# Spreading the inverse softmax sums over channels: ScalarE copies and 128-column transposes for 64-column products

## The chip, the cores and the metric

One core of a Trainium2 chip runs the whole program in one launch. The metric is the device time in microseconds (us). A time is the median of several runs; beside it stands one profiled execution, from which all rows below come.

## The reference, cut to what matters

Two decoder layers serve a prompt of 1024 tokens and a sample group of 8 sequences with 4 new tokens each, with the same weights, all in fp32. In each layer one projection gives the queries, keys and values of two mixers; both mixers are attentions, their outputs are normed, joined and projected, and a SwiGLU block follows. For the prompt, the change touches the division of each attention's output by its softmax sum:

```python
p = jnp.exp(s - m)
den = jnp.sum(p, axis=-1, keepdims=True)
if sink is not None:
    den = den + jnp.exp(sink - m)
...
o = jnp.einsum('nbhgij,nbjhd->nbhgid', p, v2.astype(jnp.float32)) / den
```

There are 8 heads of 64 channels in each mixer. Mixer a (three dilations, which the kernel folds into one causal attention with a mask) has no sink; mixer b (a window of 128) has one sink per head.

## The kernel before, in words

Five engines run one instruction queue each, written out by hand, and meet through semaphores. Every queue is worked in order. SBUF holds the activations transposed: channels on the 128 partitions, tokens along the free axis. Heads go in pairs: two heads of 64 channels fill the partitions, so each mixer has 4 pairs, p = 0 to 3.

A layer has a projection stage, an attention stage, an output projection and a SwiGLU stage; at `meet` all engines wait for each other. The attention stage is a pipeline over 64 steps d: for pair p, query tile i of 128 tokens, and mixer m ("a" and "b" in turn). In step d TensorE does, in this order, the scores of step d+2 (`score`, L1427), the product of probabilities and values of step d-1 (`mix`, L1452), the second half of the scores where there are more than four key tiles, and the transposes of the probabilities of step d, first head (`turn_probs`, L1438), then second head. VectorE masks the scores and takes their minimum (L1065) and copies the product out of PSUM into `xm` (L1071). ScalarE does the exponentials of step d+1 (`softmax`, L755; the accumulated sum lands in a column of `sum_p`) and copies the transposed probabilities out of PSUM (`keep_probs`, L765). ScalarE's order in a step is: softmax of head 0, turns, copies of head 0, softmax of head 1, turns, copies of head 1.

The turns are the second thread of the stage. The sample group's attention, and what is spread below, is a list of 148 turns, and a table `FILL` says how many of them each half of a step takes up, the same number on all three engines. TensorE takes the first half's turns between `score` and `mix`, and the second half's between the `turn_probs` of the two heads. All turns share PSUM banks 6 and 7: `s_filled` counts banks that TensorE has filled, `s_read` the banks that were emptied.

The spread, which the change rewrites, divides the outputs of a pair of heads by their sums. The sums lie with queries on the partitions (one column of `sum_p` for each step and head, 32 for a pair); the outputs lie with channels on the partitions and queries along the free axis. So a column has to be turned into a row and repeated over 64 partitions. It takes five turns:

- Turn 0: ScalarE takes two exponentials for the sinks (L795); VectorE adds them (L1128) and takes the reciprocal of the 32 columns into `inv_p` (L1130).
- Turns 1 to 4, q = 0 to 3 (mixer a, tokens 0 to 511, then 512 to 1023; then mixer b): TensorE fills a bank, and VectorE multiplies 512 columns of `xm` by it (L1136). For each of the four query tiles and both heads TensorE multiplies a column of `inv_p`, broadcast to 64 columns, with the identity (L1501): 8 products for a bank, and each leaves two records in the trace. Before the first, TensorE waits for the reciprocal (`sums_ready`); at each bank it waits for the bank to be empty. Such a wait of TensorE's stands alone, with an instruction that adds to a counter behind it (`waits_alone`).

With the schedule's numbers worked out, the turns of the first three spreads fall as follows in each layer (turn 0 always one half step ahead of the first turn 1, or beside it):

| pair | ahead of `mix` | between the two `turn_probs` |
|---|---|---|
| 0 | turns 1, 2 (step 28) | turns 3, 4 (step 28) |
| 1 | turn 3 (step 43) | turns 1, 2 (step 42); turn 4 (step 43) |
| 2 | turn 2 (step 57); turn 4 (step 58) | turns 0, 1 (step 56); turn 3 (step 57) |

Pair 3 comes behind the last step: its spread has nothing beside it, and `meet` follows.

Of the kernel before, what the change touches and what calls it, by code (L numbers as in the profile page):

```python
# [20 lines left out]
ACT = mybir.ActivationFunctionType  # L21
# [4 lines left out]
P = 128  # L26
# [3 lines left out]
QT = SEQ // P  # L30
# [6 lines left out]
HD = 64  # L37
HA, HB, KVB = 8, 8, 2
NP = HA // 2
# [65 lines left out]
def trunk(nc, x_prompt, x_sample, cache_a, cache_b, attn_norm, w_in, q_norm_a, k_norm_a, q_norm_b,  # L105
# [5 lines left out]
    with ExitStack() as ctx:  # L111
        ctx.enter_context(nc.allow_non_contiguous_dma(reason="small gains are laid on partitions"))

        def tensor(scope, name, shape, dt=F32):
            return scope.enter_context(nc.sbuf_tensor(name, shape, dt))
# [41 lines left out]
        sum_p = tensor(mixer, "sum_p", [P, NP * 4 * QT])  # L157
        min_first = tensor(mixer, "min_first", [P, 4])
        sink_p = tensor(mixer, "sink_p", [P, 2, QT])
        inv_p = tensor(mixer, "inv_p", [P, 4 * QT])  # L160

        pairs = ExitStack()
        h_hi = tensor(pairs, "h_hi", [P, DC, T], F32R)
# [29 lines left out]
        v_far = tensor(attend, "v_far", [NFAR + TS, 4, WA])  # L193
        v_last = tensor(attend, "v_last", [P, P])
        v_new_b = tensor(attend, "v_new_b", [TS, P])
        attend.close()
        mixer.close()

# [93 lines left out]
        mix_kept = Signal("mix_kept", ND)  # L292
        sink_exped = Signal("sink_exped", 2 * NP)
        sums_ready = Signal("sums_ready", 2 * NP)
        normed = Signal("normed", 4 * NP)

        def probs_of(d, hh):
            p, m, i = DSTEPS[d]
# [352 lines left out]
        def _(act):  # L651
# [43 lines left out]
            with act.Fori(0, DEPTH) as l:  # L695
# [96 lines left out]
                def spread(p):  # L792
                    act.wait_ge(exped.sem, exped.at(l, 32 * p + 32))
                    for hh in range(2):
                        nc.scalar.activation(sink_p[:, hh, :], min_p[:, 32 * p + 2 + hh:32 * p + 32:4], ACT.Exp,  # L795
                                             bias=sinks[:, p + NP * hh:p + NP * hh + 1]).then_inc(sink_exped.sem, 1)

                def sample():
                    for pr in range(NP):
                        keep_near(0, pr)  # L800
                        yield
                        yield
                    yield
                    for b in range(NB):
                        yield
                        yield
                        yield
                        if b + 1 < NB:
                            for pr in range(NP):
                                keep_near(b + 1, pr)  # L810
                                if pr == 0:
                                    exps(b)
                                yield
                                if pr == 0:
                                    exps_b()
                                yield
                        else:
                            exps(b)
                            exps_b()
                            yield  # L820
                            yield
                            yield
                            yield
                        n = use_turned(b, 0)
                        nc.scalar.activation(pt_s[:, 0:4, :].rearrange("p c (r k) -> p c r k", r=NP),
                                             ps[:, sample_bank(n), :].rearrange("p (c r k) -> p c r k", c=4, r=NP
                                                                                )[:, :, :, 0:2 * TS],
                                             ACT.Copy).then_inc(s_read[n % 2].sem, 1)
                        yield
                        yield  # L830
                        yield
                        n = use_mixed(b)
                        nc.scalar.activation(rows_s[:], ps[:, sample_bank(n), :], ACT.Copy).then_inc(s_read[n % 2].sem, 1)
                        yield
                        yield
                        if b in SPREAD_AFTER:
                            spread(SPREAD_AFTER[b])
                            yield
                            yield
                            yield  # L840
                            yield
                            yield

                beside = sample()
                for d in range(-2, ND + 1):
# [10 lines left out]
                    if 0 <= d < ND:  # L856
                        keep_probs(d, 1)
                next(beside, None)
                spread(NP - 1)
                meet(act, l, 0)  # L860

                for k in (1, 2):
# [59 lines left out]
        def _(dve):  # L922
# [43 lines left out]
            with dve.Fori(0, DEPTH) as l:  # L966
# [158 lines left out]
                def spread(p):  # L1125
# [1 line left out]
                    window = sum_p[:, 32 * p:32 * p + 32].rearrange("p (i m h) -> p m h i", m=2, h=2)[:, 1]  # L1127
                    nc.vector.tensor_tensor(window, window, sink_p[:], ALU.add).then_inc(sums_ready.sem, 1)  # L1128
                    dve.wait_ge(sums_ready.sem, sums_ready.at(l, 2 * p + 1))
                    nc.vector.reciprocal(inv_p[:], sum_p[:, 32 * p:32 * p + 32]).then_inc(sums_ready.sem, 1)  # L1130
                    yield
                    dve.wait_ge(mix_kept.sem, mix_kept.at(l, 16 * p + 16))
                    for q in range(4):
# [161 lines left out]
        def _(pe):  # L1295
# [33 lines left out]
            with pe.Fori(0, DEPTH) as l:  # L1329
# [161 lines left out]
                    mm.then_inc(s_filled.sem, 1)  # L1491

                def spread(p):
                    pe.wait_ge(sums_ready.sem, sums_ready.at(l, 2 * p + 2))
                    pe.sem_inc(waits_alone, 1)
                    for q in range(4):
                        bank = sample_bank(use_spread(p, q))
                        for i in range(4):
                            for hh in range(2):
                                at = 4 * (4 * (q % 2) + i) + 2 * (q // 2) + hh  # L1500
                                mm = pe.matmul(ps[hh * HD:(hh + 1) * HD, bank, i * P:(i + 1) * P],  # L1501
                                               inv_p[:, at:at + 1].broadcast_to((P, HD)), ident[:],
                                               start=True, stop=True)
                        mm.then_inc(s_filled.sem, 1)
                        yield

# [201 lines left out]
```

## Time and profile before

| | us |
|---|---|
| median of 3 runs (3083.42 to 3084.25) | 3083.45 |
| the profiled execution, its own time | 3081.73 |
| its span, first to last instruction | 3080.1 |
| TensorE matmuls busy (94% of the span) | 2887.1 |
| VectorE busy (39%) | 1189.6 |
| ScalarE busy (27%) | 825.4 |
| GpSimd busy (16%) | 507.9 |

Engines are named PE (TensorE matmul), PEld (TensorE weight load, which overlaps the matmuls), DVE (VectorE), ACT (ScalarE), POOL (GpSimd). L1501 is a line of the kernel. `ps<-ident,p_a` names what is written and read; `128*64 128x64` is the form of the array in use and the tile. In a timeline row the first number is the start in us from the span's start, the second how long the (merged) instructions took; in brackets stands how long the engine had been idle and what released it. "issue" means that nothing in the profile explains the idle time. The granted clock (PEclk) is TensorE's, 1.00 for 2.4 GHz and 0.50 for 1.2 GHz.

### The profile page before, as it was taken

What the parts mean: (1) busy time and instruction counts of PE and PEld (TensorE: products, weight loads), DVE (VectorE), ACT (ScalarE), POOL (GpSimd) and SP (SyncE); (2) the same over time, 40 slices, a digit from 0 to 9 for tenths busy, and PEclk for the clock granted to TensorE, in tenths of its full rate; (3) what the DMA queues carried; (4) which work ended last, traced back from release to release, by engine and by line L of the source; (5) the groups of instructions that cost most, each with busy time, mean ns of one, the idle gap of its engine ahead of it and who ended that gap; (6) DMA issues with size and microseconds to landing.
All of it is one profiled execution on the core that took longest, in us unless ns stands there. A gap on an engine that the chain in (4) does not pass through costs nothing.

```text
span 3080.1 us, 52475 instructions
## 1 busy us (share of the span) xinstructions
PE 2887.1 (94%) x19546; PEld 2666.2 (87%) x19546; DVE 1189.6 (39%) x2524; ACT 825.4 (27%) x1612; POOL 507.9 (16%) x211
## 2 busy tenths in 40 slices
PE   4999999969899999999969999997889999999998
PEld 4999666569899999999959996665879999999998
DVE  5444555442422222223254445554442222223223
ACT  2111556531211121111031126565221111111110
POOL 1222000012211121112022210000221211122110
PEclk6999999979899999999989999998889999999999
DMA  4121453121455545411021224431245454444111
GB/s 157 43 62 49 117 150 101 51 91 62 166 187 184 179 152 178 151 41 45 9 93 49 55 60 142 128 99 40 91 139 171 152 178 151 151 158 158 41 41 56
DMA packets 182635, 333.36 MB, mean 108 GB/s; under 512 B 30481, under 2 KB 142097, under 8 KB 179665
## 3 DMA queue, kind: packets, MB, share of 16 engines
q1 hardware_dynamic: 171632, 195.20, 20.2%
q0 software_dynamic: 2816, 135.99, 13.3%
q8 instruction: 91, 1.49, 0.2%
q10 hardware_dynamic: 8032, 0.17, 0.2%
q14 instruction: 64, 0.52, 0.1%
HBM read 309.08 MB, written 157.94 MB: 152 GB/s over the span
## 4 chain that ended last, share of the span: by engine, by line
PE 90%; DVE 4%; issue 2%; ACT 2%; DMA 1%; DVEq 0%; ACTq 0%; SPq 0%
PE ps L404 68%; PE ps L1438 4%; PE ps L1452 3%; PE ps L1427 3%; PE ps L1348 2%; PE ps L1501 1%; PE ps L1358 1%; PE ps L1489 1%; PE ps L1470 1%; DVE g_lo L960 1%; DVE t_buf L945 1%; PE ps L1313 1%; DVE hf L945 1%; PE ps L1477 1%; DMA kt_all<-in_x_prompt_dram 1%
## 5 line engine op out<-in xcount | busy, mean ns | idle before, releaser
L404 PE MATMUL ps<-g_hi,f_hi 128*128 128x352 f32 x2496 | 815.6, 327 | 32.7 <-DVE g_lo L960 32.7
L404 PE MATMUL ps<-g_hi,f_lo 128*128 128x352 f32 x2496 | 811.3, 325 | 0.0
L404 PE MATMUL ps<-g_lo,f_hi 128*128 128x352 f32 x2496 | 810.0, 325 | 0.0
L404 PEld LDWEIGHTS ps<-g_hi,f_hi 128*128 128x128 f32 x2496 | 475.1, 190 | 38.2 <-DVE g_lo L960 38.2
L629 POOL TENSOR_TENSOR f_lo<-f_raw,f_hi 128x2048 fp32r<-128x2048 f32 x66 | 303.9, 4618 | 1195.8 <-ACT f_hi L877 1195.8
L404 PEld LDWEIGHTS ps<-g_hi,f_lo 128*128 128x128 f32 x2496 | 475.9, 191 | 0.0
L404 PEld LDWEIGHTS ps<-g_lo,f_hi 128*128 128x128 f32 x2496 | 475.6, 191 | 0.0
L1271 DVE TENSOR_TENSOR silu<-silu,ps 128x352 f32<-128x352 f32 x132 | 68.8, 521 | 820.0 <-ACT silu L899 820.0
L1281 DVE TENSOR_TENSOR xm<-xm,ps 128x352 f32<-128x352 f32 x528 | 271.0, 520 | 199.6 <-PE ps L404 199.6
L404 PE MATMUL ps<-a_hi,f_hi 128*128 128x352 f32 x1056 | 340.6, 323 | 0.0
L404 PE MATMUL ps<-a_hi,f_lo 128*128 128x352 f32 x1056 | 338.4, 320 | 0.0
L404 PE MATMUL ps<-a_lo,f_hi 128*128 128x352 f32 x1056 | 338.2, 320 | 0.0
L404 PE MATMUL ps<-h_hi,w_hi 128*128 128x352 f32 x864 | 288.5, 334 | 14.6 <-DVE h_lo L960 14.6
L404 PE MATMUL ps<-h_lo,w_hi 128*128 128x352 f32 x864 | 279.7, 324 | 0.0
L404 PE MATMUL ps<-h_hi,w_lo 128*128 128x352 f32 x864 | 278.9, 323 | 0.0
L899 ACT ACTIVATE silu<-ps 128x352 f32<-128x352 f32 x132 | 61.3, 465 | 653.4 <-PE ps L404 653.2
L404 PEld LDWEIGHTS ps<-a_hi,f_lo 128*128 128x128 f32 x1056 | 198.4, 188 | 0.0
L404 PEld LDWEIGHTS ps<-a_hi,f_hi 128*128 128x128 f32 x1056 | 198.1, 188 | 0.0
L404 PEld LDWEIGHTS ps<-a_lo,f_hi 128*128 128x128 f32 x1056 | 197.9, 187 | 0.0
L765 ACT ACTIVATE pt<-ps 128x512 f32<-128x512 f32 (+3 forms) x320 | 133.8, 438 | 218.0 <-PE ps L1438 217.3
L404 PEld LDWEIGHTS ps<-h_hi,w_hi 128*128 128x128 f32 x864 | 163.4, 189 | 19.1 <-DVE h_lo L960 17.4
L404 PEld LDWEIGHTS ps<-h_hi,w_lo 128*128 128x128 f32 x864 | 164.1, 190 | 0.0
(166 smaller groups left out, 3360.7 us busy)
## 6 DMA issues: line engine op xcount, KB each, us to landing
out_dram<-in_cache_a_dram POOLq DMA_DIRECT2D x16, 8176.0 KB, 27.2
f_raw<-in_w_gate_up_dram SPq DMA_DIRECT2D x44, 1024.0 KB, 6.3
f_raw<-in_w_down_dram SPq DMA_DIRECT2D x22, 1024.0 KB, 4.9
k_near<-in_cache_a_dram SPq DMA_DIRECT2D x16, 1024.0 KB
v_near<-in_cache_a_dram SPq DMA_DIRECT2D x16, 1024.0 KB
w_raw<-in_w_in_dram SPq DMA_DIRECT2D x28, 512.0 KB, 3.9
k_far<-in_cache_a_dram SPq DMA_DIRECT2D x16, 768.0 KB
v_far<-in_cache_a_dram SPq DMA_DIRECT2D x16, 768.0 KB
```

Source lines behind the costliest of these rows:

```text
L404: mm = pe.matmul(out, left(a, c), right(b, c), start=(start and c == 0 and k == 0), stop=(stop and c == n - 1 and k == 2))
L629: nc.gpsimd.tensor_tensor(f_lo[j][:], f_raw[j % 2][:], f_hi[j][:].bitcast(F32), ALU.subtract).then_inc(f_split.sem, 1)
L765: nc.scalar.activation(pt[:, g % 4, 0:(b - a) * P], ps[:, 3 + g % 2, 0:(b - a) * P], ACT.Copy).then_inc(pt_ready.sem, 1)
L899: nc.scalar.activation(silu[:, k % 2, :], ps[:, 2 * (k % 2), 0:W], ACT.Silu).then_inc(silued.sem, 1)
L945: nc.vector.tensor_tensor(acc[:, 0:T], acc[:, 0:T], sq[:, 0:T], ALU.add).then_inc(sq_added.sem, 1)
L960: nc.vector.tensor_tensor(lo[:, first + c - 1, :], hf[(c - 1) % 2][:], hi[:, first + c - 1, :].bitcast(F32), ALU.subtract).then_inc(lo_rea ...
L1271: nc.vector.tensor_tensor(silu[:, k % 2, :], silu[:, k % 2, :], ps[:, 2 * (k % 2) + 1, 0:W], ALU.mult).then_inc(gated.sem, 1)
L1281: nc.vector.tensor_tensor(xs, xs, ps[:, 4 + (n * DC + d) % 4, 0:W], ALU.add).then_inc(ffn_added.sem, 1)
L1348: mm = pe.matmul(ps[0:rows_of(t), bank, 2 * t:2 * t + 2], t_buf[1][:, t * P:t * P + rows_of(t)], blocks[:], start=True, stop=True)
L1427: pe.matmul(ps[:, k % 3, 0:w], xm[half, p + (NP if m == "b" else 0), i * P:(i + 1) * P], kt_all[half, 1 + p if m == "a" else 0, first:firs ...
L1438: mm = pe.transpose(ps[:, 3 + g % 2, (c - a) * P:(c - a + 1) * P], probs_of(d, hh)[:, c * P:(c + 1) * P], ident[:])
L1452: mm = pe.matmul(ps[half, 5, 0:P], v_all[:, 1 + p if m == "a" else 0, tiles[c], half], pt[:, g % 4, (c % 4) * P:(c % 4 + 1) * P], start=(c ...
```

## The change

`inv_p` becomes 128 x 8 x 128 and moves to the attention stage's memory. VectorE writes the reciprocal over `sum_p`. In turn 1 ScalarE waits for it (`sums_ready`) and copies the inverses of mixer a into `inv_p`, each repeated over 64 channels: one activation of 128x1024 from a broadcast input. In turn 3 it waits until TensorE has filled the bank of q = 1, and does the same for mixer b into the same tile. TensorE waits in each turn for the copy that it needs (`inv_wide`), and fills a bank with four transposes of 128 columns instead of eight products of 64 columns. The turns keep their places.

```diff
--- before.py
+++ after.py
@@ -157,7 +157,6 @@
         sum_p = tensor(mixer, "sum_p", [P, NP * 4 * QT])
         min_first = tensor(mixer, "min_first", [P, 4])
         sink_p = tensor(mixer, "sink_p", [P, 2, QT])
-        inv_p = tensor(mixer, "inv_p", [P, 4 * QT])
 
         pairs = ExitStack()
         h_hi = tensor(pairs, "h_hi", [P, DC, T], F32R)
@@ -193,6 +192,7 @@
         v_far = tensor(attend, "v_far", [NFAR + TS, 4, WA])
         v_last = tensor(attend, "v_last", [P, P])
         v_new_b = tensor(attend, "v_new_b", [TS, P])
+        inv_p = tensor(attend, "inv_p", [P, QT, P])
         attend.close()
         mixer.close()
 
@@ -292,7 +292,7 @@
         mix_kept = Signal("mix_kept", ND)
         sink_exped = Signal("sink_exped", 2 * NP)
         sums_ready = Signal("sums_ready", 2 * NP)
-        normed = Signal("normed", 4 * NP)
+        inv_wide = Signal("inv_wide", 2 * NP)
 
         def probs_of(d, hh):
             p, m, i = DSTEPS[d]
@@ -794,6 +794,17 @@
                     for hh in range(2):
                         nc.scalar.activation(sink_p[:, hh, :], min_p[:, 32 * p + 2 + hh:32 * p + 32:4], ACT.Exp,
                                              bias=sinks[:, p + NP * hh:p + NP * hh + 1]).then_inc(sink_exped.sem, 1)
+                    yield
+                    act.wait_ge(sums_ready.sem, sums_ready.at(l, 2 * p + 2))
+                    inverse = sum_p[:, 32 * p:32 * p + 32].rearrange("p (i m h o) -> p m i h o", m=2, h=2, o=1)
+                    for m in range(2):
+                        if m == 1:
+                            act.wait_ge(s_filled.sem, s_filled.at(l, use_spread(p, 1) + 1))
+                        nc.scalar.activation(inv_p[:].rearrange("p i (h d) -> p i h d", h=2),
+                                             inverse[:, m].broadcast_to((P, QT, 2, HD)), ACT.Copy
+                                             ).then_inc(inv_wide.sem, 1)
+                        yield
+                        yield
 
                 def sample():
                     for pr in range(NP):
@@ -834,12 +845,7 @@
                         yield
                         yield
                         if b in SPREAD_AFTER:
-                            spread(SPREAD_AFTER[b])
-                            yield
-                            yield
-                            yield
-                            yield
-                            yield
+                            yield from spread(SPREAD_AFTER[b])
 
                 beside = sample()
                 for d in range(-2, ND + 1):
@@ -856,7 +862,8 @@
                     if 0 <= d < ND:
                         keep_probs(d, 1)
                 next(beside, None)
-                spread(NP - 1)
+                for _ in spread(NP - 1):
+                    pass
                 meet(act, l, 0)
 
                 for k in (1, 2):
@@ -1127,7 +1134,7 @@
                     window = sum_p[:, 32 * p:32 * p + 32].rearrange("p (i m h) -> p m h i", m=2, h=2)[:, 1]
                     nc.vector.tensor_tensor(window, window, sink_p[:], ALU.add).then_inc(sums_ready.sem, 1)
                     dve.wait_ge(sums_ready.sem, sums_ready.at(l, 2 * p + 1))
-                    nc.vector.reciprocal(inv_p[:], sum_p[:, 32 * p:32 * p + 32]).then_inc(sums_ready.sem, 1)
+                    nc.vector.reciprocal(sum_p[:, 32 * p:32 * p + 32], sum_p[:, 32 * p:32 * p + 32]).then_inc(sums_ready.sem, 1)
                     yield
                     dve.wait_ge(mix_kept.sem, mix_kept.at(l, 16 * p + 16))
                     for q in range(4):
@@ -1491,16 +1498,13 @@
                     mm.then_inc(s_filled.sem, 1)
 
                 def spread(p):
-                    pe.wait_ge(sums_ready.sem, sums_ready.at(l, 2 * p + 2))
-                    pe.sem_inc(waits_alone, 1)
                     for q in range(4):
                         bank = sample_bank(use_spread(p, q))
+                        pe.wait_ge(inv_wide.sem, inv_wide.at(l, 2 * p + q // 2 + 1))
+                        pe.sem_inc(waits_alone, 1)
                         for i in range(4):
-                            for hh in range(2):
-                                at = 4 * (4 * (q % 2) + i) + 2 * (q // 2) + hh
-                                mm = pe.matmul(ps[hh * HD:(hh + 1) * HD, bank, i * P:(i + 1) * P],
-                                               inv_p[:, at:at + 1].broadcast_to((P, HD)), ident[:],
-                                               start=True, stop=True)
+                            mm = pe.transpose(ps[:, bank, i * P:(i + 1) * P],
+                                              inv_p[:, 4 * (q % 2) + i, :], ident[:])
                         mm.then_inc(s_filled.sem, 1)
                         yield
```

## Rows read from the trace of the kernel before

**Rows 1.** Both attention stages: length, busy PE, PEld, DVE, ACT, POOL, clock, DMA.
```profile
327.50:632.00 304.50, 282.61 (x2526) 185.11 (x2524) 156.83 (x584) 178.22 (x513) 0.00 (x0) 0.97 0.37 106
1842.90:2147.50 304.60, 283.16 (x2520) 185.02 (x2520) 155.75 (x581) 177.11 (x511) 0.00 (x0) 0.96 0.36 105
```

**Rows 2.** Waits in the first attention stage: total us, times, longest us.
```profile
PE ps L1501 <- DVE inv_p L1130: 5.1, 3, 2.5
```

**Rows 3.** Groups: a ScalarE activation of 128x1024 from a broadcast input.
```profile
L711 ACT ACTIVATE t_buf<-head_means 128x1024 f32<-128x1024 f32 x26 | 27.6, 1060 | 131.9 <-DVE head_means L996 131.9
```

**Rows 4.** Timeline (start us, us, engine, line): eight transposes, at either clock.
```profile
464.26 0.86 PEld L1438 LDWEIGHTS ps<-ident,p_a 128*128 128x128 f32 x8 [0.17 <-issue]
...
617.74 1.57 PEld L1438 LDWEIGHTS ps<-ident,p_a 128*128 128x128 f32 x8 [0.33 <-issue]
```

**Rows 5.** Timeline: a ScalarE result and the TensorE work that waits for it alone.
```profile
612.65 0.60 ACT L833 ACTIVATE rows_s<-ps 128x512 f32<-128x512 f32 x1 [0.21 <-PE ps L1574]
613.51 0.30 PEld L1582 LDWEIGHTS ps<-pt_s,v_last 128*128 128x128 f32 x2 [1.84 <-issue]
```

**Rows 6.** Timeline around the spread of pair 0, layer 0.
```profile
449.43 1.75 PEld L1501 LDWEIGHTS ps<-ident,inv_p 128*64 128x64 f32 x32 [2.32 <-issue]
451.12 0.50 PEld L1452 LDWEIGHTS ps<-pt,v_all 128*64 128x64 f32 x8
454.81 0.20 ACT L755 ACTIVATION_READ_ACCUMULATOR p_b<-p_b,min_p 128x1 f32 x1
455.67 0.75 PEld L1438 LDWEIGHTS ps<-ident,p_a 128*128 128x128 f32 x7 [0.17 <-issue]
```

**Rows 7.** Timeline around the spread of pair 1, layer 0.
```profile
515.47 0.20 ACT L755 ACTIVATION_READ_ACCUMULATOR p_b<-p_b,min_p 128x1 f32 x1
516.33 0.64 PEld L1438 LDWEIGHTS ps<-ident,p_a 128*128 128x128 f32 x6 [0.17 <-issue]
518.58 1.34 PEld L1452 LDWEIGHTS ps<-pt,v_all 128*64 128x64 f32 x24
518.77 0.20 ACT L755 ACTIVATION_READ_ACCUMULATOR p_a<-p_a,min_p 128x1 f32 x1
520.47 0.85 PEld L1501 LDWEIGHTS ps<-ident,inv_p 128*64 128x64 f32 x16 [0.17 <-issue]
```

**Rows 8.** Timeline around the spread of pair 2, layer 0.
```profile
582.77 0.35 DVE L1130 RECIPROCAL inv_p<-sum_p 128x32 f32<-128x32 f32 x1
583.39 1.03 PEld L1501 LDWEIGHTS ps<-ident,inv_p 128*64 128x64 f32 x16 [2.67 <-issue]
584.76 0.93 PEld L1438 LDWEIGHTS ps<-ident,p_a 128*128 128x128 f32 x5 [0.33 <-issue]
588.12 1.12 PEld L1452 LDWEIGHTS ps<-pt,v_all 128*64 128x64 f32 x20
590.81 0.20 PEld L1438 LDWEIGHTS ps<-ident,p_b 128*128 128x128 f32 x2 [0.17 <-issue]
591.06 0.19 ACT L755 ACTIVATION_READ_ACCUMULATOR p_a<-p_a,min_p 128x1 f32 x1
```

**Rows 9.** Timeline around the spread of pair 3, at the stage's end.
```profile
627.21 1.75 PEld L1501 LDWEIGHTS ps<-ident,inv_p 128*64 128x64 f32 x32 [1.33 <-issue]
628.37 0.69 DVE L1136 TENSOR_TENSOR xm<-xm,ps 128x512 f32<-128x512 f32 x1 [1.43 <-PE ps L1501]
631.21 0.69 DVE L1136 TENSOR_TENSOR xm<-xm,ps 128x512 f32<-128x512 f32 x1 [0.19 <-PE ps L1501]
```

**Rows 10.** Short stretches, columns as in Rows 1 (clock before the DMA share).
```profile
580.00:585.00 5.00, 2.53 (x26) 1.81 (x23) 1.57 (x7) 1.64 (x6) 0.00 (x0) 0.91 0.87 280
585.00:590.00 5.00, 5.00 (x51) 3.68 (x52) 2.43 (x7) 1.73 (x5) 0.00 (x0) 0.75 0.44 105
617.70:621.60 3.90, 3.88 (x18) 3.06 (x16) 0.29 (x1) 2.27 (x5) 0.00 (x0) 0.50 0.00 0
621.60:622.00 0.40, 0.00 (x0) 0.00 (x0) 0.00 (x0) 0.32 (x1) 0.00 (x0) 0.99 0.00 0
```

## Prediction

> **What bounds the kernel now.** The table of time shows TensorE busy for 94% of the span, but that is a mean over stages, and the change lies in the two attention stages alone. So I read first the windows of these stages: in each of the two, 304.5 us long, TensorE is busy for 282.6 and ScalarE for 178 [rows 1]. The two agree within a few tenths, so one layer is worked out and doubled. The reader should see that TensorE sets the pace, and that ScalarE is idle for four tenths of the stage. This invites the thought that work moved from the one to the other is work saved. The waits speak otherwise: already now TensorE stood three times, for up to 2.5 us, with the spread products behind the reciprocal [rows 2]. TensorE works its queue in order, so whatever the spread waits for, `mix` and `turn_probs` behind it wait too. Hence the third view, the timeline around each spread: who is ready when, in which queue order.
>
> **The prices.** A copy of 128x1024 from a broadcast input took ScalarE 1.06 [rows 3]; there are two for a pair. Eight transposes of 128x128 took TensorE 0.86 at the full clock and 1.57 at half [rows 4], so a bank of four costs 0.43, or 0.79. From the end of a ScalarE result to TensorE's next work behind a wait of this kind passed 0.26 (613.25 to 613.51) [rows 5]. Of the products that go, two banks (32 records of weight loads) took 1.75 [rows 6] and one bank 0.85 [rows 7]: TensorE saves 0.42 to 0.44 a bank. Between a 128*64 product and a 128*128 transpose TensorE shows a gap of 0.17, and 0.33 at half clock [rows 6, 8]: transposes beside `turn_probs` lose these gaps, ahead of `mix` they gain one. From the reciprocal's end to TensorE passed 0.27 (583.12 to 583.39) [rows 8]. That ScalarE takes up the copy the moment the reciprocal is there is assumed; a lag would only add.
>
> At nothing I cost the in-place reciprocal (same 128x32), the new place of `inv_p`, and the waits at the second bank of a copy, which is already there; a wait with its counter stands before each bank now, and the 32 records still ran in 1.75 without a gap [rows 6]. The DMA queues lose and gain no instruction; SyncE's key and value loads hang on the count of filled banks and shift with it. VectorE's multiplies start when their bank is full; behind them stand copies and masks that follow TensorE by a step and shift with it.
>
> **The walk, layer 0.** The copy stands in ScalarE's queue behind the softmax of its half step, and that softmax behind the copies of the transposes that TensorE has just made. So TensorE can't have the inverses early: ScalarE must first finish what TensorE gave it.
>
> *Pair 0.* The reciprocal ends at 449.16 (449.43 less 0.27). Copy to 450.22, TensorE at 450.48, eight transposes to 451.35, gap, `mix` at 451.52 for 451.12 [rows 6]: +0.40. In the second half, softmax ended at 455.01 [rows 6], now 455.41; copy to 456.47; TensorE at 456.73; eight transposes; `turn_probs` at 457.60 for 455.67: **+1.93** in all.
>
> *Pair 1.* Softmax ends at 515.67 [rows 7]; copy to 516.73, TensorE 516.99, transposes to 517.86 where `turn_probs` began at 516.33: +1.53. The next softmax, ended at 518.97 [rows 7], hangs on this and ends at 520.50; copy to 521.56, TensorE 521.82, four transposes and a gap, `mix` at 522.42 for 518.58: +3.84. The last bank has its inverses by then and saves 0.42 and two gaps of 0.17: **+3.08**.
>
> *Pair 2.* Reciprocal to 583.12 [rows 8], copy to 584.18, TensorE 584.44. The clock is at half there, so 0.79: `turn_probs` at 585.23 for 584.76, +0.47. The second bank, 0.79 and a gap of 0.33 for some 1.03, adds 0.09: `mix`, at 588.12 before, follows at 588.68. Softmax ended at 591.25 [rows 8], now 591.81; copy 592.87, TensorE 593.13, `turn_probs` at 593.56 for 590.81: +2.75. The last bank saves 0.42: **+2.33**.
>
> *Pair 3* has nothing beside it. The reciprocal ends at 626.94 (627.21 less 0.27) [rows 9]. Copy to 628.00, TensorE 628.26, two banks by 629.13. A full bank was seen by VectorE 0.28 after its last weight load (627.21 and half of 1.75, to 628.37) [rows 9]; the second copy waits for the same, so it starts at 629.41, ends 630.47; TensorE 630.73, two banks by 631.60; the third multiply from 631.44 to 632.13, the last to 632.82. Before, the last ended at 631.90 [rows 9]: **+0.92**.
>
> Sum: 1.93 + 3.08 + 2.33 + 0.92 = 8.26 a layer, 16.5 in both. Bounds: with the eight handovers of a layer at nothing, 8 x 0.26 = 2.1 less, 12.3 in both.
>
> **The clock** is the cost that the trace only brackets. After the stall ahead of pair 2's products, 2.67 us idle on the weight side [rows 8], the granted clock was 0.91 in 580 to 585 and 0.75 in 585 to 590 [rows 10]: 5 x 0.09 + 5 x 0.25 = 1.7 us of clock lost, and the same in layer 1 by its mean of 0.96 [rows 1]. The idle time of pair 0, 2.32, cost none: its 32 loads ran on in 1.75 [rows 6]. The change makes five new idle times a layer. Pair 0: from 447.11 (449.43 less 2.32) to 450.48, 3.4 us; then from 454.15 (455.67 less a gap and two banks, later by 0.40) to 456.73, 2.6. Pair 1: 514.41 (516.33 less the same) to 516.99, and 519.26 (518.58 less a bank, later by 1.53) to 521.82, 2.6 each. Pair 2: 590.35 (590.81 less a gap and a bank, later by 0.56) to 593.13, 2.8. Nothing is the lower bound, 1.7 at each of ten places, 17, the upper. Two of the five lie above the idle time that cost a dip, three between it and the one that cost none, so I take two: 4 x 1.7 = 6.8.
>
> So 16.5 + 6.8 = 23.3 on the profiled execution's 3081.73, 3105.0; the median of the runs stands 1.72 above that execution, so 3106.8. About 0.2%, 6 us, is what a measurement here can tell from no change.
>
> A word on transposes and the clock. While TensorE did nothing but 16 transposes, from 617.7 to 621.6, the granted clock stood at 0.50, and right behind them it was 0.99 [rows 10]: they were work enough to raise it. The Trainium skill, "TensorE: Matmul & The Clock Gate", section "Part 4: PE-mode transpose", says that transposes don't count as activity and leave the clock low. By it the forecast would be the second rival's; this trace speaks against the rule.
>
> **The rivals.**
> 1. *The saving arrives.* If each copy were done before TensorE comes to the bank, only prices would count: 32 banks, 0.43 saved at each, 14, and gaps of 0.17 on balance at pair 0 (two lost, one gained), 0.51 at pair 1, some 0.67 at pair 2 (part of them 0.33), 1.35 a layer; so 3083.45 - 17 = 3066. The point that decides is ScalarE's lead: it needs the copy's 1.06 and 0.26 between the end of its softmax and TensorE's arrival, a lead of 1.3 us. Rows speak against: in pair 1 softmax ends at 515.67 [rows 7], and TensorE is at the bank at 514.41, 1.3 ahead of it instead of behind. For it speaks only ScalarE's idle share. Chance 0.09.
> 2. *The clock stays low wherever transposes stand.* All five stalls and the tail, 12 x 1.7 = 20 on 16.5: 3120. For it the edge above, against it rows 10. Chance 0.06.
> 3. *The stalls are taken up later.* TensorE is idle for 22 us of a stage [rows 1]; if a stall lets ScalarE and VectorE run ahead and later waits shrink by more than six tenths of 8.3 a layer, with no dip of the clock, some 5 us are left: 3088, no measurable change. Against it: the other queues are fed by TensorE, so they stop with it. Chance 0.07.
>
> That the change doesn't do what it says can't be: a product with the identity and a transpose both turn the column into rows.
>
> **How the numbers follow.** The forecast of new waits has 0.78. Its own bounds are 3083.5 + 12.3 = 3096 and 3083.5 + 33.5 = 3117; for a part taken up later the range goes to 3094. So 3094 to 3117, with 0.2 outside: both rivals 1 and 2 and most of 3. Slower: 0.78 + 0.06 = 0.84. Same: 0.07. Faster: 0.09.
>
> **What would show it.** TensorE's new transposes wait for a ScalarE copy twice in each spread, eight times a layer, for 1 to 3 us; the second copy of pair 1 costs most. The transposes of a bank take 0.43, the copy 1.06. The attention stages grow by 6 to 17 us each, and nothing else does. The granted clock shows one to three more dips a layer. I am wrong if TensorE's wait for the copy is short: then ScalarE had its lead, and rival 1 is right. If waits are there and the stage doesn't grow, it is rival 3.

## The result and the profile after

The changed kernel takes 3103.88 us (median of 7 runs, 3094.99 to 3110.39) beside 3083.42 (7 runs, 3077.93 to 3088.80) before: a ratio of 1.0071, with a 95% interval of 1.0054 to 1.0087. It is slower by 20.5, within the range and 3 below the forecast. The profiled execution of the changed kernel took 3109.99, with a span of 3108.4 (before: 3080.1), so it is one of the longer runs; where that matters, a second profile of the same kernel (span 3103.7, below) stands beside it.

The busy time of each engine over the whole span, from the page of the changed kernel:

```profile
PE 2886.4 (93%) x19162; PEld 2659.9 (86%) x19162; DVE 1190.2 (38%) x2524; ACT 841.5 (27%) x1628; POOL 508.0 (16%) x211
```

TensorE is busy as long as before (2886.4 for 2887.1) with 384 instructions less, ScalarE for 16 us more. So busy time doesn't explain the 28 us of span. Where they are, the windows tell: the windows of the program cut at the two attention stages, first of the kernel before, then of the changed one (columns as in [rows 1]; these cuts reach over the stages' last multiplies):

```profile
325.46:632.08 306.62, 284.32 (x2538) 186.51 (x2537) 158.10 (x590) 180.06 (x515) 0.00 (x0) 0.97 0.37 106
632.08:1839.72 1207.64, 1145.57 (x7164) 1135.28 (x7165) 425.07 (x654) 232.66 (x292) 253.97 (x103) 0.96 0.33 107
1839.72:2147.48 307.76, 285.49 (x2538) 186.76 (x2537) 158.10 (x590) 180.06 (x514) 0.00 (x0) 0.96 0.36 105
```

```profile
325.48:649.27 323.79, 288.28 (x2346) 185.32 (x2345) 158.14 (x590) 188.09 (x523) 0.00 (x0) 0.92 0.34 100
649.27:1857.03 1207.76, 1146.40 (x7164) 1136.10 (x7164) 425.58 (x654) 232.71 (x292) 254.21 (x103) 0.96 0.33 107
1857.03:2174.12 317.09, 280.57 (x2346) 182.52 (x2345) 157.97 (x590) 188.00 (x523) 0.00 (x0) 0.95 0.35 102
```

Between the stages nothing changed (1207.64 and 1207.76). The stages grew by 17.2 and 9.3, though in the second TensorE is busy for 4.9 us less: the transposes do save it work. ScalarE's 8 us more a stage are the copies, and it is idle for some 130 us of each stage still. In the first stage the clock fell from 0.97 to 0.92, which makes the same work longer there, and hides the saving in the sum above.

Next the waits of the first stage, the row that answers to [rows 2]:

```profile
PE ps L1506 <- ACT inv_p L803: 18.3, 8, 3.3
```

Eight waits for a copy, 18.3 us, where three for the reciprocal took 5.1. The groups of the changed kernel (busy us, mean ns | idle before) give the prices:

```profile
L1506 PEld LDWEIGHTS ps<-ident,inv_p 128*128 128x128 f32 x128 | 19.9, 187 | 45.6 <-issue 45.4
L803 ACT ACTIVATE inv_p<-sum_p 128x1024 f32<-128x1024 f32 x16 | 16.8, 1052 | 7.4 <-PE ps L1506 3.8 <-DVE sum_p L1137 3.6
```

A copy takes 1.052 us as forecast. The record of a transpose's weight load takes 187 ns in the mean; in a kernel below, where the clock stays up, the same 128 take 143. Last the timeline of layer 0, which answers to [rows 6] to [rows 9]: pairs 0 and 1 in detail, then TensorE's rows behind the waits of pairs 2 and 3 (two waits for each pair):

```profile
450.41 0.19 ACT L755 ACTIVATION_READ_ACCUMULATOR p_b<-p_b,min_p 128x1 f32 x1
450.50 1.05 ACT L803 ACTIVATE inv_p<-sum_p 128x1024 f32<-128x1024 f32 x1
451.66 1.26 PEld L1506 LDWEIGHTS ps<-ident,inv_p 128*128 128x128 f32 x8 [3.26 <-issue]
...
457.93 0.20 ACT L755 ACTIVATION_READ_ACCUMULATOR p_b<-p_b,min_p 128x1 f32 x1
458.03 1.05 ACT L803 ACTIVATE inv_p<-sum_p 128x1024 f32<-128x1024 f32 x1
459.19 1.57 PEld L1506 LDWEIGHTS ps<-ident,inv_p 128*128 128x128 f32 x8 [2.47 <-issue]
...
523.04 0.20 ACT L755 ACTIVATION_READ_ACCUMULATOR p_b<-p_b,min_p 128x1 f32 x1
523.13 1.05 ACT L803 ACTIVATE inv_p<-sum_p 128x1024 f32<-128x1024 f32 x1
524.30 0.86 PEld L1506 LDWEIGHTS ps<-ident,inv_p 128*128 128x128 f32 x8 [2.47 <-issue]
...
527.62 0.20 ACT L755 ACTIVATION_READ_ACCUMULATOR p_a<-p_a,min_p 128x1 f32 x1
527.71 1.05 ACT L803 ACTIVATE inv_p<-sum_p 128x1024 f32<-128x1024 f32 x1
528.88 0.42 PEld L1506 LDWEIGHTS ps<-ident,inv_p 128*128 128x128 f32 x4 [2.60 <-issue]
529.47 1.29 PEld L1459 LDWEIGHTS ps<-pt,v_all 128*64 128x64 f32 x24 [0.17 <-issue]
...
596.06 0.72 PEld L1506 LDWEIGHTS ps<-ident,inv_p 128*128 128x128 f32 x4 [3.67 <-issue]
...
605.45 0.47 PEld L1506 LDWEIGHTS ps<-ident,inv_p 128*128 128x128 f32 x4 [2.69 <-issue]
...
643.25 1.54 PEld L1506 LDWEIGHTS ps<-ident,inv_p 128*128 128x128 f32 x8 [2.27 <-issue]
...
646.39 1.57 PEld L1506 LDWEIGHTS ps<-ident,inv_p 128*128 128x128 f32 x8 [1.61 <-issue]
```

At pairs 0 and 1 four times the same picture: the copy starts 0.09 or 0.10 us after softmax's last record has begun, which is 0.1 before that record ends, and TensorE goes on 0.11 or 0.12 after the copy's end (451.55 to 451.66), having stood for 2.5 to 3.3. (At the first of the four the reciprocal, too, had only just ended, at 450.45.) At pair 1 the eight transposes took 0.86, at pair 0 they took 1.26 and 1.57. The windows show why, around the stalls of pair 0 (first two), of pair 1 (next two), and at two places without a spread:

```profile
450.00:455.00 5.00, 3.31 (x18) 2.36 (x20) 3.29 (x9) 1.55 (x4) 0.00 (x0) 0.72 1.06 304
455.00:460.00 5.00, 2.74 (x15) 1.55 (x12) 1.43 (x4) 2.41 (x5) 0.00 (x0) 0.84 0.14 29
...
525.00:530.00 5.00, 2.77 (x28) 2.06 (x28) 2.60 (x7) 2.84 (x5) 0.00 (x0) 1.00 0.67 157
530.00:535.00 5.00, 4.73 (x48) 2.33 (x42) 2.98 (x8) 2.17 (x6) 0.00 (x0) 1.00 0.01 2
490.00:495.00 5.00, 5.00 (x31) 1.32 (x29) 2.50 (x7) 0.66 (x3) 0.00 (x0) 0.69 1.06 311
560.00:565.00 5.00, 5.00 (x27) 2.44 (x28) 2.04 (x8) 1.44 (x7) 0.00 (x0) 0.66 0.33 111
```

In this profile the clock fell behind both stalls of pair 0, and behind neither of pair 1.

### The profile page after: what moved, and what is told of

It reads as the page before. It is cut to its first block, busy times and chain, and to the rows that moved or that the text cites. A ratio compares the mean times of both kernels' runs of the same rounds, so it can differ in the third digit from the quotient of the medians.

```text
span 3108.4 us, 51769 instructions
## 1 busy us (share of the span) xinstructions
PE 2886.4 (93%) x19162; PEld 2659.9 (86%) x19162; DVE 1190.2 (38%) x2524; ACT 841.5 (27%) x1628; POOL 508.0 (16%) x211
## 3 DMA queue, kind: packets, MB, share of 16 engines
q0 software_dynamic: 2816, 135.99, 13.2%
## 4 chain that ended last, share of the span: by engine, by line
PE 89%; DVE 5%; ACT 3%; issue 2%; DMA 1%; ACTq 0%; DVEq 0%; SPq 0%
PE ps L404 68%; PE ps L1445 4%; PE ps L1459 4%; PE ps L1434 3%; PE ps L1355 2%; DVE g_lo L967 1%; PE ps L1496 1%; PE ps L1365 1%; PE ps L1506 1%; PE ps L1477 1%; DVE t_buf L952 1%; PE ps L1320 1%; DVE hf L952 1%; DVE hf L962 1%; PE ps L1484 1%
```

## How far it is the waits, and how far the clock

To part the two, I summed (1 - granted clock) x length over windows of 2 us through each attention stage: the clock time lost there. Four stages ran the changed kernel's code at different losses (two in each of its profiles), which shows what a lost microsecond costs: from about 317.0 at a mean loss of 14.45 to 323.79 at 25.2, 6.8 us for 10.75, or 0.63 (the fourth, 319.20 at 18.3, lies within 0.3 of that line). The factor is an estimate; the two stages of two kernels below, which differ by 5.1 and 6.8 of lost clock, give 0.5 and 0.8, and kernels whose stages differ by 1.7 to 3.3 give 0.1 to 1.2. With 0.5 or 0.8 the rest of the changed kernel, below, would lie between 12.5 and 17.8. The table compares single profiled executions, which can stand some us from their kernels' medians (for the transposes alone the spans differ from before by 18.9, the medians by 14.3). With the factor, each kernel's growth in its two stages against the kernel before (306.62 and 307.76 us, with 10.2 and 12.0 lost) splits so (us, profiled executions; "clock" is 0.63 x the loss above before's 22.2):

| kernel | both stages | lost | growth | of it clock | rest |
|---|---|---|---|---|---|
| changed | 640.9 | 39.7 | +26.5 | +11.0 | +15.5 |
| changed, again | 636.1 | 32.7 | +21.7 | +6.6 | +15.1 |
| transposes alone | 593.4 | 11.9 | -21.0 | -6.5 | -14.5 |
| copies alone | 642.3 | 24.0 | +27.9 | +1.1 | +26.8 |
| copies twice | 657.5 | 43.1 | +43.1 | +13.2 | +29.9 |
| idle filled | 620.7 | 11.9 | +6.3 | -6.5 | +12.8 |
| copies early | 595.1 | 20.3 | -19.3 | -1.2 | -18.1 |
| products early | 599.7 | 10.2 | -14.7 | -7.6 | -7.1 |
| mixed | 586.8 | 6.8 | -27.6 | -9.7 | -17.9 |

The rest column estimates what the order of work is worth; it is read with each experiment.

The lost clock itself needs a second look, for part of it has nothing to do with the change. In the first 114 us of a stage no spread stands yet, and all the kernels do the same work; there the stages lost between 0 and 6.8, the kernel before 11.9 in its two, the changed kernel 6.8 in one profile and 1.7 in the other. This is the clock's own scatter from execution to execution. The kernel before shows it with TensorE busy:

```profile
331.00:339.00 8.00, 8.00 (x39) 4.21 (x38) 3.53 (x15) 4.28 (x17) 0.00 (x0) 0.57 1.09 313
```

From there to the end of the stages the loss is 10.2 before, 32.8 and 31.0 in the changed kernel, 22.1 with the copies alone, 6.8 with the transposes alone, 8.5 with the idle time filled, 20.2 with the copies early and 6.8 with the mixed kernel. So where the spreads stand the change loses 21 to 23 us more of clock, and the table's clock column shows less of it only because the profile of before had lost more ahead of them.

## The experiments

The theory: TensorE stands at each spread until ScalarE has finished softmax and then the copy, and what the transposes save is less than that. Rivals: the transposes themselves hold the clock low; ScalarE's 8 us of added work is the cost, wherever it stands.

**Transposes without copies** (from the kernel before; both heads are divided by the first head's sums, which leaves the second head's inverses out of the computation):

```diff
-                            for hh in range(2):
-                                at = 4 * (4 * (q % 2) + i) + 2 * (q // 2) + hh
-                                mm = pe.matmul(ps[hh * HD:(hh + 1) * HD, bank, i * P:(i + 1) * P],
-                                               inv_p[:, at:at + 1].broadcast_to((P, HD)), ident[:],
-                                               start=True, stop=True)
+                            at = 4 * (4 * (q % 2) + i) + 2 * (q // 2)
+                            mm = pe.transpose(ps[:, bank, i * P:(i + 1) * P],
+                                              inv_p[:, at:at + 1].broadcast_to((P, P)), ident[:])
```

> The transposes without the copies: TensorE waits for the reciprocal as before and turns one column of it, broadcast to 128 channels, with four transposes a bank. Both heads of a pair get the first head's inverse, so the output differs. Theory of waits (TensorE stands behind ScalarE's copies, and what it stands for costs clock besides): without copies the saving arrives, 32 banks at 0.43 less and 2.7 us of gaps, 3083.4 - 17 = 3066, between 3061 and 3071. Rival, the clock (transposes don't keep the clock up, and that costs the time): no saving, 3083 or more, with the granted clock low behind each spread. Rival, ScalarE's load: as the theory of waits.

Measured: 3065.36 (5 runs, 3062.31 to 3067.46) beside 3079.66 (9 runs): 0.9951 (0.9937 to 0.9964), 14.3 faster. TensorE's waits for the reciprocal are unchanged, and the first two banks of pair 1 lie in TensorE's queue without a gap, with a clock of 1.00 right behind them:

```profile
PE ps L1500 <- DVE inv_p L1130: 5.1, 3, 2.5
```

```profile
510.34 0.64 PEld L1438 LDWEIGHTS ps<-ident,p_a 128*128 128x128 f32 x6 [0.55 <-issue]
510.94 0.90 PEld L1500 LDWEIGHTS ps<-ident,inv_p 128*128 128x128 f32 x8
...
511.82 0.69 PEld L1438 LDWEIGHTS ps<-ident,p_a 128*128 128x128 f32 x6
```

```profile
512.00:517.00 5.00, 5.00 (x51) 3.66 (x49) 3.45 (x9) 3.40 (x8) 0.00 (x0) 1.00 1.04 308
```

So the saving is there (14 of the 17 that I expected), and transposes by themselves do not hold the clock low.

**Copies without transposes** (from the changed kernel; the products read the widened tile):

```diff
-                            mm = pe.transpose(ps[:, bank, i * P:(i + 1) * P],
-                                              inv_p[:, 4 * (q % 2) + i, :], ident[:])
+                            for hh in range(2):
+                                mm = pe.matmul(ps[hh * HD:(hh + 1) * HD, bank, i * P:(i + 1) * P],
+                                               inv_p[:, 4 * (q % 2) + i, hh * HD:(hh + 1) * HD], ident[:],
+                                               start=True, stop=True)
```

> The copies and their waits as in the changed kernel, but the 64-column products of before, which read the widened tile. Theory of waits: the walk with 1.73 to 1.75 for two banks instead of 0.87 and 0.11 for a handover gives 3.4 at pair 0, 4.8 at pair 1, 3.5 at pair 2 and 2.1 at pair 3, 13.8 a layer, 27.6 in both: 3111, and with dips of the clock 3111 to 3128. Rival, the clock: no transposes in the spread, so near the kernel before, 3083 to 3090. Rival, ScalarE's load: 16 copies of 1.05 at most, 3083 to 3100.

Measured: 3112.62 (4 runs, 3111.34 to 3117.77), 1.0110 (1.0095 to 1.0126), 33.0 slower than before. The waits are those of the changed kernel (17.9 in eight), so they belong to the copies and not to the transposes; by the table 26.8 of the growth is the order of work, and not the clock:

```profile
PE ps L1507 <- ACT inv_p L803: 17.9, 8, 3.3
```

The products themselves did not become dearer by the widened tile: two banks took 1.76 and 1.75 at pair 0, as before.

```profile
448.11 1.76 PEld L1507 LDWEIGHTS ps<-ident,inv_p 128*64 128x64 f32 x32 [3.26 <-issue]
...
454.75 1.75 PEld L1507 LDWEIGHTS ps<-ident,inv_p 128*64 128x64 f32 x32 [2.47 <-issue]
```

These are the idle times that the changed kernel has at pair 0, to the last digit, and here the clock did not fall behind either.

The two halves of the change, -14.3 and +33.0, add to 18.7 where the whole measured 20.5, alike within the intervals.

**Each copy twice** (from the changed kernel; the second copy waits for the first, TensorE for the second):

```diff
+                        act.wait_ge(inv_wide.sem, inv_wide.at(l, 4 * p + 2 * m + 1))
+                        nc.scalar.activation(inv_p[:].rearrange("p i (h d) -> p i h d", h=2),
+                                             inverse[:, m].broadcast_to((P, QT, 2, HD)), ACT.Copy
+                                             ).then_inc(inv_wide.sem, 1)
...
-                        pe.wait_ge(inv_wide.sem, inv_wide.at(l, 2 * p + q // 2 + 1))
+                        pe.wait_ge(inv_wide.sem, inv_wide.at(l, 4 * p + 2 * (q // 2) + 2))
```

> The changed kernel with each copy made twice, the second behind the end of the first; TensorE waits for the second. Theory of waits: each copy is on TensorE's path whole, so 16 more copies of 1.05 and a step of some 0.1 between the two add 16 to 19 to the changed kernel: 3104 + 17 = 3121, with other dips of the clock 3114 to 3128. Rival, the clock: the transposes are the same, 3104. Rival, ScalarE's load: part of it hidden, 3104 to 3112.

Measured: 3126.27 (5 runs, 3125.72 to 3129.43), 1.0151 (1.0137 to 1.0165), 46.6 slower than before, 26 more than the changed kernel's 20.5. The time lies within the 3114 to 3128 that I had expected, though above the 16 to 19 that I had put on the copies, and the waits of the first stage bear the theory out. They grew from 18.3 to 26.7, by 8.4:

```profile
PE ps L1510 <- ACT inv_p L807: 26.7, 8, 4.4
```

That is eight times a copy of 1.05: each microsecond added to ScalarE's chain there is one that TensorE stands. In time the stages grew without the clock by 14 to 15 more (29.9 against 15.1 to 15.5), near the 16.8 of the sixteen copies, and the rest is put down to the clock.

**The copies ahead of TensorE** (from the changed kernel: for pairs 0 to 2 the sinks' exponentials, the reciprocal and the first copy move into the turns of the sample's block ahead of the spread, and the second copy into turn 2; pair 3 stays):

```diff
+                                if pr == 1 and b in SPREAD_AFTER:
+                                    sinks_exped(SPREAD_AFTER[b])
+                                if pr == 3 and b in SPREAD_AFTER:
+                                    widen(SPREAD_AFTER[b], 0)
...
-                            yield from spread(SPREAD_AFTER[b])
+                            yield
+                            yield
+                            widen(SPREAD_AFTER[b], 1)
+                            yield
+                            yield
+                            yield
```

> The changed kernel with the same work in other places, pairs 0 to 2: the sinks, the reciprocal and the first copy some turns earlier, in the sample's turns between its keys, and the second copy right behind the first two banks instead of behind the next softmax; pair 3 as in the changed kernel. Theory of waits: no wait is left at the three pairs; 24 banks at 0.43 less (10.3), gaps of 2.7, and the idle times that the kernel before has at pairs 0 and 2 (1.5 and 2.5 us of standing matmuls and a dip of 1.7, twice) go too, less about 1 for each tail: 3083.4 - 23 = 3060, between 3053 and 3070. Rival, the clock: the same transposes, so as slow as the changed kernel, 3095 to 3104. Rival, ScalarE's load: the same work on ScalarE, 3090 to 3104.

Measured: 3061.34 (5 runs, 3057.59 to 3063.94), 0.9937 (0.9923 to 0.9951), 18.3 faster than before, less than the 23 that I had expected, but on the side that only the theory of waits allows. The same copies and the same transposes now gain, so ScalarE's load is not the cost. The waits of the first stage fell to

```profile
PE ps L1522 <- ACT inv_p L805: 3.4, 2, 2.1
```

and these two are the tail's. At pair 0 the first copy is done 11 us before TensorE comes to it:

```profile
431.38 1.04 ACT L805 ACTIVATE inv_p<-sum_p 128x1024 f32<-128x1024 f32 x1
...
443.60 0.85 PEld L1522 LDWEIGHTS ps<-ident,inv_p 128*128 128x128 f32 x8 [0.76 <-issue]
...
444.74 1.06 ACT L805 ACTIVATE inv_p<-sum_p 128x1024 f32<-128x1024 f32 x1
```

**The changed kernel again**, beside the next three:

> The changed kernel itself, on the same chip and beside the same runs as the three below: 3100 to 3107, ratio 1.0054 to 1.0087 as before.

Measured: 3103.07 (5 runs, 3102.86 to 3105.22) beside 3081.55 (15 runs): 1.0068 (1.0054 to 1.0082), 21.5 slower.

**TensorE kept at work while it waits** (from the changed kernel; twelve transposes of the identity go into the bank that is overwritten next):

```diff
+                        if q % 2 == 0:
+                            for i in range(12):
+                                pe.transpose(ps[:, bank, (i % 4) * P:(i % 4 + 1) * P], ident[:], ident[:])
                         pe.wait_ge(inv_wide.sem, inv_wide.at(l, 2 * p + q // 2 + 1))
```

> The changed kernel, and ahead of each wait for a copy TensorE makes 12 transposes of the identity into the bank that it fills next, 1.3 us of work within an idle time of 2.3 us or more. The waits end when they ended, as the copies do. If the part of the loss beyond the waits is the clock that falls behind the idle times, more work makes it faster: the eight handovers at 0.11 instead of 0.26 leave waits of 7.1 a layer, 14 in both, so 14 above the kernel before, 6 to 8 below the changed kernel, with fewer stretches of granted clock at half. If the clock is not what the rest of the loss is: as the changed kernel, or up to 3 above.

Measured: 3088.96 (11 runs, 3086.01 to 3091.23), 1.0023 (1.0014 to 1.0032): 192 transposes that nobody needs made the changed kernel 14 faster, twice what I had expected. The copies still come behind softmax, and TensorE still waits for them behind the filling, but the clock stays up:

```profile
448.94 0.86 PEld L1509 LDWEIGHTS ps<-ident,inv_p 128*128 128x128 f32 x8 [1.22 <-issue]
...
454.82 0.86 PEld L1509 LDWEIGHTS ps<-ident,inv_p 128*128 128x128 f32 x8 [1.16 <-issue]
```

```profile
L1509 PEld LDWEIGHTS ps<-ident,inv_p 128*128 128x128 f32 x128 | 14.1, 143 | 19.5 <-issue 19.3
```

```profile
450.00:455.00 5.00, 4.05 (x34) 2.91 (x34) 2.55 (x7) 2.41 (x5) 0.00 (x0) 1.00 0.55 123
455.00:460.00 5.00, 5.00 (x56) 3.49 (x56) 2.88 (x8) 2.10 (x4) 0.00 (x0) 1.00 0.00 0
```

In the first profile of the changed kernel the clock of the first window was 0.72; in its second the clock fell behind the second stall of pair 0 alone (0.76 in 455 to 460). The lost clock over both stages fell to 11.9, below the 22.2 of the kernel before. What is left, +12.8, is by the table the waits without their clock. This also bears on the rule named in the prediction (the Trainium skill, "TensorE: Matmul & The Clock Gate", "Part 4: PE-mode transpose", that the full clock doesn't engage for transposes, because they don't count as busy in the same way): no other work than transposes was added here, and the clock is higher by it. For these fp32 transposes the measurement decides against the rule.

**The inverses early, products kept** (from the kernel before: sinks and reciprocal moved as above, and the products read `sum_p`; no copies, no transposes):

```diff
+                                if pr == 1 and b in SPREAD_AFTER:
+                                    sinks_exped(SPREAD_AFTER[b])
...
+                            if b in SPREAD_AFTER:
+                                invert(SPREAD_AFTER[b])
```

> The kernel before with its 64-column products and no copies; only the sinks and the reciprocal stand earlier for pairs 0 to 2, at the same turns as in copies_early. It parts the gain of copies_early in two. Theory of waits: the two idle times of the kernel before at pairs 0 and 2 go, 1.5 and 2.5 us and a dip of 1.7 a layer, 11 in both: 8 to 12 below the kernel before, and copies_early below it by the transposes' saving of some 10 to 13 less 2 for the tails. Rival (the gain of copies_early is the transposes' alone): no change to the kernel before.

Measured: 3067.46 (5 runs, 3062.49 to 3069.35), 0.9949 (0.9936 to 0.9963): 14.1 faster, above what I expected. Of the waits of [rows 2], 5.1 in the first stage, only the tail's 1.1 is left, so 4.0 go in a stage and 8.0 in both; by the table 7.1 of the gain is the order of work, and the rest is clock. So a good part of what the early copies gain over the kernel before comes from the earlier reciprocal. Its two stages show again what the clock does to the same code:

```profile
324.99:622.11 297.12, 277.08 (x2538) 182.77 (x2537) 157.72 (x590) 179.74 (x515) 0.00 (x0) 0.99 0.38 109
1829.89:2132.42 302.53, 283.09 (x2538) 186.70 (x2537) 157.70 (x590) 180.06 (x514) 0.00 (x0) 0.97 0.37 107
```

**Mixed** (the early copies, and products for pair 3, where nothing covers a copy):

```diff
-                widen(NP - 1, 0)
-                widen(NP - 1, 1)
...
+                            if p == NP - 1:
+                                for hh in range(2):
+                                    at = 32 * p + 4 * (4 * (q % 2) + i) + 2 * (q // 2) + hh
+                                    mm = pe.matmul(ps[hh * HD:(hh + 1) * HD, bank, i * P:(i + 1) * P],
+                                                   sum_p[:, at:at + 1].broadcast_to((P, HD)), ident[:],
+                                                   start=True, stop=True)
+                                continue
```

> copies_early with pair 3 (nothing beside it) done by products as before, which read the reciprocals in place; transposes and early copies for pairs 0 to 2. Theory of waits: the tail's two waits for copies go, 0.9 to 2 us a layer: 2 to 4 below copies_early, 20 to 27 below the kernel before, the fastest of all. Rival (tail costs nothing): as copies_early, 18 below.

Measured: 3058.39 (5 runs, 3053.05 to 3060.84), 0.9920 (0.9907 to 0.9934): 23.2 faster than before, the best of all. Against the early products, which differ from it by the transposes and copies of pairs 0 to 2 alone, it is 9 faster by the medians and 10.8 by the table's last column; 24 banks at 0.43 make 10.3. Against the early copies, which ran on another chip, it is 3 faster by the medians and 5 by the distances to before; their intervals overlap, so that the tail is better left alone is not shown by the times. The table gives the difference to the clock: the first stage's tail ran at half clock there, and at full here.

## Why the prediction was right, and where a term was off

*The mechanism* was right: eight waits a layer, from 1.2 to 3.3 us long, and only the attention stages grew, by 9 to 17 us each where 6 to 17 was said. The idle times of pairs 0 to 2 were put at 3.4, 2.6, 2.6, 2.6 and 2.8; they were 3.26, 2.47, 2.47, 2.60 and, in the second half of pair 2, 2.69. The copy (1.06, measured 1.052) and the bank of transposes (0.43; 0.42 for four at pair 1) were right.

*The sum of the waits*, 16.5 in both layers, is by the table 15.1 to 15.5, and 12.8 with the filling. The step that failed in size is the handover, 0.26 from [rows 5]: from the copy's end to TensorE passed 0.11. Eight times 0.15 is 1.2 a layer, and 14.1 in both would have been the sum. A second, smaller term goes the same way: the walk starts a copy at the end of softmax's last record, and it starts 0.1 earlier. Pair 1, which ran at the full clock, shows both: from the reciprocal on, `mix` was 3.32 later (predicted 3.84; two waits shorter by 0.25 make 3.34) and the whole spread 2.47 (3.08; 2.58). With the filling, the lower bound of 12.3, with the handovers at nothing, was nearly reached.

*The clock* is the term whose size came out by luck. It was put at 6.8, four dips of 1.7, and the table gives 6.6 in the second profile and 11.0 in the first. But where the spreads stand, the loss grew by 21 to 23 us of clock, as much as a dozen dips and not four ("one to three more dips a layer" held in no stage). Two things that the forecast didn't have made up for it: a lost microsecond cost by the estimate 0.63 and not 1, and the profile of before had by chance lost 5 to 10 more ahead of the spreads.

The reason was not right either. I took a dip at the two idle times above 2.67, none below. In the second profile the 3.26 at pair 0 brought no dip there, and the 2.47 behind it did:

```profile
448.19 0.96 PEld L1506 LDWEIGHTS ps<-ident,inv_p 128*128 128x128 f32 x8 [3.26 <-issue]
...
454.19 1.57 PEld L1506 LDWEIGHTS ps<-ident,inv_p 128*128 128x128 f32 x8 [2.47 <-issue]
```

In layer 0 the same 2.47 brought none at pair 1, and with products, in the copies alone, neither idle time of pair 0 did. And the clock fell at 490 to 495, as it did at 560 to 565, where TensorE was busy throughout and no spread stands. So the length of the idle time doesn't decide by itself. By the losses above, the waits with products behind them cost 12 us of clock more than before, and with transposes behind them 21 to 23, while transposes with no more than the old waits cost none (6.8 against 10.2); why the two together cost more was not found out. The early copies, too, lost 20.2, with no waits left but the tail's, and the mixed kernel, which differs in the tail alone, 6.8. The count of five idle times also left out the first wait of pair 2, since the kernel before had one there: it grew from 2.67 to 3.67, and the clock behind it fell for longer (0.57 in 592 to 604, 5.2 lost, against 1.7 before).

Pair 3 cost 2.09 and not 0.92 because its sixteen transposes ran at half clock, 1.54 and 1.57 for eight: [rows 9] had full clock there, and I had carried that over.

*Rival 1* (the saving arrives, 3066, if ScalarE leads by 1.3 us) is a true statement of the condition: without the copies the kernel took 3065, and with the copies moved ahead 3061, though much of that gain is the earlier reciprocal's. In the change as made the lead was never there. *Rival 2* (the clock stays low wherever transposes stand) fell as it was put: transposes without copies lost less clock than the products before them, and more transposes raised it. Its 20 us of lost clock were reached all the same, behind the waits, and cost less time than it said. *Rival 3* (stalls taken up later) fell: by the estimate the rest of 15.1 and 15.5, and 12.8 with the filling, lies about the 14.1 of the walk, so what the stalls cost stayed.

## What to carry to other kernels

Work moved to an idle engine is free only if that engine can do it before the busy one asks: count the lead at the place in its queue, not its idle share. Here sixteen copies cost 33 us where they stood, behind softmax or the reciprocal; twelve of them, moved ahead (at pair 0 by eleven microseconds), cost next to nothing, for the mixed kernel gains over the early products about what its transposes save. Where an early place exists for part of the work only (pairs 0 to 2), change that part: the mixed kernel, with the tail left as it was, takes 0.992 of the time before.

## What was not expected of the hardware

Work without use made the kernel faster: twelve transposes ahead of each wait, 25 us of matmul time in all, took 14 us off, through the granted clock. A lost microsecond of clock cost by the estimate some 0.6 and not 1 in these stages; that other waits overlap with the slower work would explain it, but no run was made for that. And the clock fell in places where TensorE had stood busy, in the kernel before too (0.57 in 331 to 339), and after the same idle times at one place and not at another; why is open.
